# A stream of 169 weight pieces, loaded two to a transfer from the fifth on

**Profiler page.** The page is one execution under the profiler, slowest core; times in us unless marked ns, Lnnn a source line. Parts: engine busy times, 40 slices in busy tenths (PEclk is TensorE's granted clock), DMA queues, the critical chain, the costliest instruction groups (busy, mean ns, idle before and its releaser), DMA issues.

```text
span 1053.9 us, 13698 instructions
## 1 busy us (share of the span) xinstructions
PE 1033.2 (98%) x5554; PEld 872.3 (83%) x5554; DVE 663.7 (63%) x945; ACT 517.5 (49%) x631; POOL 82.5 (8%) x56
## 2 busy tenths in 40 slices
PE   8999999999999999999999999999999999999997
PEld 7977788888887788778888888788888888999886
DVE  5995754545558886865445456766554567777554
ACT  6336453444455676654434446654544444344433
POOL 4981000000010000100000001000000000000000
PEclk9999999999999999999999999999999999999999
DMA  8855765554553532565555554546555454554531
GB/s 312 255 165 119 237 221 182 195 199 166 194 186 133 200 120 81 200 225 195 187 179 192 200 169 157 184 183 231 205 199 179 149 192 175 186 200 160 201 118 40
DMA packets 30382, 191.68 MB, mean 182 GB/s; under 512 B 3688, under 2 KB 6248, under 8 KB 8432
## 3 DMA queue, kind: packets, MB, share of 16 engines
q1 hardware_dynamic: 24912, 179.32, 47.6%
q0 software_dynamic: 2096, 7.79, 3.2%
q10 hardware_dynamic: 3312, 3.71, 1.3%
HBM read 187.58 MB, written 3.21 MB: 181 GB/s over the span
## 4 chain that ended last, share of the span: by engine, by line
PE 91%; DVE 5%; ACT 2%; issue 1%; POOL 0%; ACTq 0%; POOLq 0%; DVEq 0%
PE bank L270 28%; PE bank L272 28%; PE bank L271 27%; DVE w_lo L1290 2%; PE bank L314 2%; PE bank L469 1%; PE bank L386 1%; ACT w_hi L828 1%; PE bank L443 1%; DVE arena L1335 1%; PE bank L524 0%; PE bank L481 0%; PE bank L501 0%; PE bank L621 0%; PE bank L436 0%
## 5 line engine op out<-in xcount | busy, mean ns | idle before, releaser
L1290 DVE TENSOR_TENSOR w_lo<-raw,w_hi 128x2048 fp32r<-128x2048 f32 x158 | 361.4, 2291 | 209.9 <-ACT w_hi L828 209.6
L828 ACT ACTIVATE w_hi<-raw 128x2048 fp32r<-128x2048 f32 x169 | 322.5, 1910 | 166.3 <-PE bank L272 155.1
L270 PE MATMUL bank<-w_hi,x_hi 128*128 128x512 f32 x800 | 318.7, 398 | 5.8 <-ACT arena L1182 1.8
L272 PE MATMUL bank<-w_hi,x_lo 128*128 128x512 f32 x800 | 313.2, 391 | 0.0
L271 PE MATMUL bank<-w_lo,x_hi 128*128 128x512 f32 x800 | 312.3, 390 | 0.0
L270 PEld LDWEIGHTS bank<-w_hi,x_hi 128*128 128x128 f32 x800 | 150.7, 188 | 41.6 <-issue 7.3
L272 PEld LDWEIGHTS bank<-w_hi,x_lo 128*128 128x128 f32 x800 | 150.6, 188 | 32.6
L271 PEld LDWEIGHTS bank<-w_lo,x_hi 128*128 128x128 f32 x800 | 150.7, 188 | 29.3
L270 PE MATMUL bank<-w_hi,z_hi 128*128 128x512 f32 (+1 forms) x368 | 143.2, 389 | 0.2
L272 PE MATMUL bank<-w_hi,z_lo 128*128 128x512 f32 (+1 forms) x368 | 141.7, 385 | 0.0
L271 PE MATMUL bank<-w_lo,z_hi 128*128 128x512 f32 (+1 forms) x368 | 141.6, 385 | 0.0
(11 more groups left out here) (217 smaller groups left out, 766.9 us busy)
## 6 DMA issues: line engine op xcount, KB each, us to landing
raw<-in_ws SPq DMA_DIRECT2D x169, 1024.0 KB, 4.8
arena<-u_scr ACTq DMA_DIRECT2D x16, 142.0 KB, 5.6
arena<-in_rows POOLq DMA_DIRECT2D x2, 1024.0 KB, 4.9
toep<-bias_row POOLq DMA_DIRECT2D x1, 1536.0 KB, 34.6
h<-in_x_tok SPq DMA_DIRECT2D x2, 512.0 KB, 4.9
arena<-in_rows POOLq DMA_DIRECT2D x2, 512.0 KB, 5.7
arena<-toep POOLq DMA_DIRECT2D x1, 1024.0 KB, 6.5
out<-arena SPq DMA_DIRECT2D x2, 512.0 KB, 2.8
```

The source lines that it names most:

```text
L270: pe.matmul(dst, s_hi, m_hi, start=first, stop=False)
L272: return pe.matmul(dst, s_lo, m_hi, start=False, stop=last)
L828: act.activation(w_hi[:, g % SPLIT, :], raw[:, g % RAW, :], ACT.Copy).then_inc(hi_done, 1)
L1290: dve.tensor_tensor(w_lo[:, g % SPLIT, :], raw[:, g % RAW, :], w_hi[:, g % SPLIT, :].bitcast(F32), ALU.subtract).then_inc(lo_done, 1)
```

**Old kernel.**

- median of 3 runs: 1055.86 us
- profiled execution, its own time: 1055.69 us
- its span in the profile: 1053.9 us
- granted TensorE clock, mean: 0.997
- TensorE matmul busy: 1033.2 us (98%)
- VectorE busy: 663.7 us (63%)
- ScalarE busy: 517.5 us (49%)
- moved by DMA: 191.68 MB, 182 GB/s
- chain that ended last: TensorE 91%, VectorE 5%, ScalarE 2%

**Task.**

```python
def first_block(x, p, ...):
    h = x
    for i in range(2):
        if i == 0:
            h = h + conformer_conv(rms_norm(h, g), w_pw1, ..., w_pw2, ...)
        else:
            h = h + diff_attention(rms_norm(h, g), w_qkv, ..., w_o, ...)
        u = rms_norm(h, ffn_norm_g[i])
        h = h + (silu(u @ w_gate[i]) * (u @ w_up[i])) @ w_down[i]
        gate = sigmoid(rms_norm(h, ple_norm_g[i]) @ ple_w_gate[i])
        h = h + gate * (p[i] @ ple_w_proj[i])
    return h

def second_block(x, ...):
    proj = rmsnorm(x, norm_g) @ w_in            # 1024 x 12288
    ya, yb, yc = ...                            # gating, pooling, short convolution
    merged = gates[0] * (ya @ w_branch_a) + gates[1] * (yb @ w_branch_b) + gates[2] * (yc @ w_branch_c)
    return rmsnorm(x + merged @ w_out, final_g)
```

**Change tried.** The first four pieces are loaded one by one. From the fifth (g = 4) on one transfer brings two pieces to two neighbouring slots, g and g + 1 with g even; it waits until both slots are free, and its one semaphore, that of the even slot, is what ScalarE waits for at both pieces. The last piece (168) comes alone. The wait for `ld_u0` (the loads of the shifted rows of the convolution) moves from piece 13 to the pair 12 and 13.

```diff
-HELD_PIECE = 13
+HELD_PIECE = 12
...
+        def raw_landed(g):
+            slot = g % RAW
+            return raw_loaded[slot if g < RAW else slot - slot % 2], 16 * (g // RAW + 1)
...
-            for g in range(NPIECE):
-                if g >= RAW:
-                    lo_ready(sp, g - RAW)
+            for g in range(RAW):
+                sp.dma_start(raw[:, g, :], ws[g]).then_inc(raw_loaded[g], 16)
+            for g in range(RAW, NPIECE, 2):
+                two = min(2, NPIECE - g)
+                for i in range(two):
+                    lo_ready(sp, g - RAW + i)
                 if g == HELD_PIECE:
                     sp.wait_ge(S("ld_u0"), 128)
-                sp.dma_start(raw[:, g % RAW, :], ws[g]).then_inc(raw_loaded[g % RAW], 16)
+                sp.dma_start(raw[:, g % RAW:g % RAW + two, :], ws[g:g + two].rearrange("g p c -> p g c")) \
+                    .then_inc(raw_loaded[g % RAW], 16)
...
-                    act.wait_ge(raw_loaded[g % RAW], 16 * (g // RAW + 1))
+                    act.wait_ge(*raw_landed(g))
                     if g >= SPLIT:
                         act.wait_ge(w_used, g - SPLIT + 1)
                     act.activation(w_hi[:, g % SPLIT, :], raw[:, g % RAW, :], ACT.Copy).then_inc(hi_done, 1)
```

**Effect.** The kernel now needs 0.61% more time.

| | before | after |
|---|---|---|
| median | 1055.28 us (4 runs, 1053.98 to 1056.53) | 1062.15 us (4 runs, 1061.24 to 1062.75) |
| ratio, 95% interval | | 1.0061 [1.0048, 1.0074] |
| span of the profiled execution | 1053.9 us | 1060.8 us |
| TensorE busy | 1033.2 us | 1035.5 us |
| granted TensorE clock, mean | 0.997 | 0.994 |

The kernel is 0.61% slower, 6.9 us.

A forecast was written before the change was run, and what follows sets the result against it. TensorE was taken to bound the kernel, busy for 1033.2 of 1053.9 us. To an unchanged time of 1056 us it added 5 us at the first FFN's entry and 0.5 elsewhere: 1061.5 us, range 1057.5 to 1065.

The forecast's parts named there:

- The steady run of pairs: Paired loads outside the first FFN's entry: 8 to 10 us per 2 MB pair, costing no more than 1 us.
- Landing of the pair: Entry to the first FFN: pieces 14 and 15, leaving together at 104.7 us, both land at 118.5 to 120.8 us.
- The strongest way to the other side: Pieces 14 and 15 land by 115 us, having the queue to themselves; time unchanged, 1056 us; within 0.2% given 0.14.
- Instructions behind the conversion: First FFN entry: piece 14's conversion moves to about 120 us, x_hi and x_lo to 124; TensorE idles about 4 us.
- The 5 us there: Entry to the first FFN: adds to h and piece 14's residue slip to 125.8 us, x's second half by 5 us.
- The 0.5 us elsewhere: Everywhere outside the entry to the first FFN, the paired loads were to add 0.5 us.

**Why the prediction came out right, and the term that it missed.**

It gave 1061.5 us (1057.5 to 1065) for a measured 1062.15, with a loss of 5 us at the start of the first FFN and 0.5 us elsewhere; the traces show 6.0 and 0.9. As a loss that is 5.6 us forecast and 6.9 measured; the time came out closer than the loss by luck, as the median before was 0.6 us lower in the end than the one that the forecast started from. The main cause of the outcome is one of the 82 paired transfers: pieces 14 and 15. Joined, piece 14 waits for the slot of piece 15, which is free at 105.1 us instead of 78, and then shares the DMA engines with the 1.5 MB store to `toep` (34.3 us) and takes 15.8 us. With these two pieces apart again the changed kernel took 1055.94 us against 1055.39 before; with these two alone joined, the kernel before took 1061.89.

- **The steady run of pairs costs 1 us at most: right, though it is not free.** A pair was put at 8 to 10 us and takes 7.6 in the median. From piece 16 to piece 48 the conversions of the two traces stay 6.44 to 6.46 us apart, and from piece 70 to the end 6.84 to 6.89 (one aside). But in the kernel with pieces 14 and 15 apart again, the pair of 18 and 19 was 0.7 us late for ScalarE and the trace lost 0.8 us there at a stroke; in the changed kernel the larger loss just before hides it.
- **Landing of the pair, at 118.5 to 120.8 us by where pieces 15 and 16 landed before: right but for 0.2 us.** It landed by 120.97. That it is late for the store and not for its issue was shown by leaving the store out: issued at 105.7, it landed in 7.5 us, and the kernel took 1056.89 us. The strongest way to the other side, a pair that lands by 115 us, is what happens there; with the store it did not.
- **Instructions behind the conversion make TensorE idle for about 4 us: right but for one link.** The conversion of piece 14 moved from 113.95 to 120.97, and the first block of x_lo was ready at 124.1 (124 forecast). But the matmul also needed the bank that it writes, which the add to h, next in VectorE's order, released at 125.3. That made the gap 4.83 us. The remainder of piece 14 slipped to 125.84 (125.8 forecast). Putting the first split of x ahead of the conversion removed that gap and left 1059.64 us, as a second gap of 3.46 us opened at the second half of x; by the traces the move itself saved 1.0 us at most, and the rest is a fall of the clock early in the last block that this execution does not have.
- **The 5 us there: too small, as the clock was left out.** It measured 6.0. The 5 us were the delay of VectorE's work behind the remainder of piece 14, and that part came true: the factors began 5.02 us later (128.05 against 123.03), 4.6 of them beyond the 0.42 that the trace was behind by then. With them alone the second half of x would have begun at about 132.3 (127.31 and 5.02). But after the gap TensorE ran at 0.50 of full clock for 4.2 us. That delayed its transposes by 2.0 us more (from 5.45 to 7.48 us late), and it began the second half of x at 133.83, straight behind the matmul before, where it had waited 0.78 us for x_lo. So the clock was worth about 1.5 us (an estimate from these times), and 4.6 and 1.5 are the 6.0 measured, to 0.1.
- **The 0.5 us elsewhere: 0.9 measured.** 0.35 were there before the first pair left, and at that point the traces of the other kernels are between 0.05 and 1.0 us behind too, so it is no effect of the change. 0.4 arose within the attention and at its end; with pieces 14 and 15 alone joined that step was 0.02, so it belongs to the other pairs.

**What to carry to other kernels.**

A transfer that fills two slots of a ring leaves when the later one is free, so the first piece loses its lead exactly where the consumer pauses between the two: look for the longest wait between the release of two neighbouring slots, here 27 us, and at what else moves on the DMA engines then. Count the median load time last; 81 pairs, at 7.6 us in the median, cost 0.4 us here and about 1 us with the worst one undone, and one of 15.8 us cost 6. Expect the next late pair to show only when the first is mended. Here a late weight cost what was queued behind its conversion in each engine, the release of a bank among it, and not what the weight itself feeds; list those instructions for every engine that touches it before moving one.

**What the runs showed of the hardware.**

- **The clock after a gap.** A TensorE gap of 4.83 us was followed by 4.2 us at a granted clock of 0.50, one of 3.46 us (with the split of x moved ahead of the late conversion) by 5.6 us at 0.50; matmuls of 128x512 then start every 0.43 us instead of 0.23. The prediction had counted the gap alone.
- **The same wait, with and without a fall of the clock.** Early in the last block TensorE waits for 1.84 to 1.88 us in all six traces. In four of them the clock is then at 0.50 for about 3.4 us, in two it stays at 1.00, and the two kinds are 1.6 us apart from there on. That is more than most effects looked for in a kernel of 1055 us, and a median does not tell them apart.
- **A transfer of 2 MB takes less than two of 1 MB.** 2 MB land in 7.6 us in the median, 1 MB in 4.8: 2.8 us for the second MB. The load queue's packets took 44.7% of the span instead of 47.6%; the kernel was not faster for it.
- **A store beside a load.** The pair took 15.8 us with the store to `toep` in flight and 7.5 without it. The store moves 1536 KB in 34.3 us, 46 GB/s, a sixth of the 276 GB/s of a pair in 7.6 us, and still the load beside it takes twice as long. The Trainium skill ("DMA: Bandwidth & Descriptors", Queues, rings and completion order) says that a DMA engine takes turns between the queues that have work for it, a packet at a time. The trace agrees in so far as the two overlap and both go on; how the turns fell out was not measured.
